# First norm's scale and shift vectors: partial sums on three engines, or a contraction in four column groups of TensorE

## What was changed

The partial sums on VectorE, GpSimd and ScalarE are taken out. VectorE spreads each of the eight columns of cond over 32 columns once (`cond_cols`; QUAD is 32, GROUPS is 4), and this is the stationary operand of float32 matmuls that have the staged ada_w panel (128x256) as the moving one. The eight row tiles of a channel tile go to four groups of 32 output partitions, two to each, in bank 7. ScalarE copies the bank (128x512) to `mod1_rows`, and TensorE sums its partitions as before, now against `quad_first`, a column that is one in the first row of each group of 32 and zero elsewhere. The contraction of a pair is placed among the key products of the pair before it. `mod1_rows` shrinks from 8 to 4 KB a partition, and a pad keeps the addresses behind it.

```diff
@@ -192,7 +185,8 @@
             squares = sb("squares", [P, 2, D], into=a)
-            mod1_rows = sb("mod1_rows", [P, KT, 2 * P], into=a)
+            mod1_rows = sb("mod1_rows", [P, 2, HALF], into=a)
+            mod1_pad = sb("mod1_pad", [P, 2, HALF], into=a)
             keys_stage = sb("keys_stage", [P, 4, UNIT], into=a)
...
@@ -255,6 +249,8 @@
         cond = sb("cond", [P, KT])
+        cond_cols = sb("cond_cols", [P, KT, QUAD])
+        quad_first = sb("quad_first", [P, 1])
         bias1 = sb("bias1", [P, 2, KT])
...
@@ -410,7 +399,7 @@
                     elif before[0] == "mod1":
-                        sp.wait_ge(*mod1_done(before[1], 4 * before[2] + 3))
+                        sp.wait_ge(mod1_acc, 2 * before[1] + before[2] + 1)
                     elif before[:2] == ("mod", SC2):
...
@@ -456,18 +443,8 @@
-            def sum_mod1(kt):
-
-                for k in range(1, KT):
-                    pool.wait_ge(mod1_scaled, KT * MOD1_POOL.index(kt) + k + 1)
-                    if k > 1:
-                        pool.wait_ge(*mod1_done(kt, k - 1))
-                    pool.tensor_tensor(mod1_row(kt), mod1_row(kt), mod1_panel(kt, k), ALU.add).then_inc(mod1_added[1], 1)
-
             for i in range(TT):
                 token_scale(i)
-            for kt in MOD1_POOL:
-                sum_mod1(kt)
             def pool_lows(first, end):
...
@@ -560,14 +537,14 @@
-            def mod1_scale(kt, first=0, end=KT):
-
-                for k in range(first, end):
-                    if k % 4 == 0:
-                        act.wait_ge(*arrived(POS["mod1", kt, k // 4]))
-                    act.activation(mod1_panel(kt, k) if k else mod1_row(kt), mod1_panel(kt, k), ACT.Copy, scale=cond[:, k:k + 1])\
-                        .then_inc(mod1_scaled, 1)
-
+            def read_mod1(u):
+
+                act.wait_ge(mod1_acc, 4 * (u + 1))
+                if u >= 2:
+                    act.wait_ge(mod1_summed, u - 1)
+                act.activation(mod1_rows[:, u % 2, :], bank[SUM_BANK][:, :], ACT.Copy).then_inc(mod1_read, 1)
+
+            read_mod1(0)
             for i in range(3):
...
@@ -576,18 +553,10 @@
                     square(i + 3)
-                if i == TT - 4:
-                    act.wait_ge(cond_done, 1)
-                    mod1_scale(MOD1_POOL[0], 0, 3)
-                if i == TT - 3:
-                    mod1_scale(MOD1_POOL[0], 3, 6)
-                if i == TT - 2:
-                    mod1_scale(MOD1_POOL[0], 6, KT)
             act.wait_ge(setup_done, 1)
             for u in range(1, KEY_UNITS):
-                if u + 1 < KEY_UNITS:
-                    mod1_scale(MOD1_POOL[u])
+                read_mod1(u)
                 weights_hi(W_K01 + u, 1)
...
@@ -797,6 +766,12 @@
             last.then_inc(vec_done, 1)
+            v.reduce_sum(quad_first[:, :], ident[:, 0:P:QUAD], axis=mybir.AxisListType.X)
+            dve.wait_ge(setup_done, 1)
+            dve.wait_ge(cond_done, 1)
+            for k in range(KT):
+                last = v.tensor_scalar(cond_cols[:, k, :], ones[:, 0:QUAD], cond[:, k:k + 1], None, ALU.mult)
+            last.then_inc(cond_cols_done, 1)
...
@@ -813,19 +788,6 @@
                 v.tensor_scalar(x, x, rcol[:, i:i + 1], None, ALU.mult).then_inc(xt_scaled, 1)
-
-            def sum_mod1(kt, ks):
-
-                for k in ks:
-                    if k % 4 == 0:
-                        dve.wait_ge(*arrived(POS["mod1", kt, k // 4]))
-                    if k == 0:
-                        dve.wait_ge(cond_done, 1)
-                        v.tensor_scalar(mod1_row(kt), mod1_panel(kt, 0), cond[:, 0:1], None, ALU.mult).then_inc(mod1_added[0], 1)
-                    else:
-                        dve.wait_ge(*mod1_done(kt, k - 1))
-                        v.scalar_tensor_tensor(mod1_row(kt), mod1_panel(kt, k), cond[:, k:k + 1], mod1_row(kt), ALU.mult, ALU.add)\
-                            .then_inc(mod1_added[0], 1)
...
@@ -869,18 +829,11 @@
                     scale_x(i + 3)
-                if i >= TT - 3:
-                    sum_mod1(2, range(0, 3) if i == TT - 3 else range(3, 6) if i == TT - 2 else range(6, KT))
-            sum_mod1(4, range(4))
             for u in range(1, KEY_UNITS):
                 weights_lo(W_K01 + u, 1)
-                if u + 1 < KEY_UNITS:
-                    sum_mod1(2 * u + 2, range(4, KT))
-                if u + 2 < KEY_UNITS:
-                    sum_mod1(2 * u + 4, range(4))
             add_key_bias(W_K01 + KEY_UNITS - 1)
...
@@ -1181,15 +1134,25 @@
-            def mod1_sums(u):
+            def mod1_rows_acc(u):
                 if u:
-
                     pe.wait_ge(mods1_done, u)
                 for kt in (2 * u, 2 * u + 1):
-                    pe.wait_ge(*mod1_done(kt, KT - 1))
+                    for i in range(2):
+                        pe.wait_ge(*arrived(POS["mod1", kt, i]))
+                        for g in range(GROUPS):
+                            last = mm(bank[SUM_BANK][g * QUAD:(g + 1) * QUAD, (kt % 2) * 2 * P:(kt % 2 + 1) * 2 * P],
+                                      cond_cols[:, GROUPS * i + g, :], mod1_panel(kt, GROUPS * i + g), start=i == 0, stop=i == 1)
+                        last.then_inc(mod1_acc, 1)
+
+            def mod1_sums(u):
+
+                pe.wait_ge(mod1_read, u + 1)
+                for kt in (2 * u, 2 * u + 1):
                     for m in range(2):
-                        last = mm(bank[SUM_BANK][:, KT * m + kt:KT * m + kt + 1], mod1_row(kt)[:, chunk(m)], ones[:, 0:1],
+                        at = (kt % 2) * 2 * P + m * P
+                        last = mm(bank[SUM_BANK][:, KT * m + kt:KT * m + kt + 1], mod1_rows[:, u % 2, at:at + P], quad_first[:, :],
                                   start=True, stop=True)
...
@@ -1215,6 +1178,8 @@
+            pe.wait_ge(cond_cols_done, 1)
+            mod1_rows_acc(0)
             for i in range(TT // 2):
...
@@ -1230,12 +1195,16 @@
             first_keys(0, (1,))
+            mod1_rows_acc(1)
+            first_keys(0, (3,))
             mod1_sums(1)
-            first_keys(0, (3,))
             first_keys(1, (1, 3))
                 wait_split(("w", W_K01 + u))
-                first_keys(2 * u, range(4))
+                first_keys(2 * u, range(3))
+                if u + 1 < KEY_UNITS:
+                    mod1_rows_acc(u + 1)
+                first_keys(2 * u, (3,))
                 if u + 1 < KEY_UNITS:
                 else:

```

More of the change, by code:

```diff
@@ L133, in lows_made @@
     return sum((x in LOW_POOL) == (unit in LOW_POOL) for x in SPLIT_UNITS[:SPLIT_INDEX[unit] + 1])
[L136 to L144, removed]
+QUAD = 32
+GROUPS = P // QUAD
 def token_order(core):
@@ L282, in build @@
         xt_scaled, xt_turned, xt_hi, xt_read = sem("xt_scaled"), sem("xt_turned"), sem("xt_hi"), sem("xt_read")
-        mod1_added, mod1_scaled = [sem("mod1_added_dve"), sem("mod1_added_pool")], sem("mod1_scaled")
+        cond_cols_done, mod1_acc, mod1_read = sem("cond_cols_done"), sem("mod1_acc"), sem("mod1_read")
         mod1_summed, mods1_done, mod_added = sem("mod1_summed"), sem("mods1_done"), sem("mod_added")
@@ L339, in mod1_panel @@
             return staged_unit(p)[:, (k % 4) * 2 * P:(k % 4 + 1) * 2 * P]
[L341 to L346, removed]
         key_bias_rows = [scratch[:, ROPE_SLOTS - 1, 0, :], key_bias_row[:, :]]
@@ L445, in _ @@
             pool.memset(power[:, :], -0.5).then_inc(setup_done, 1)
+            pool.wait_ge(setup_done, 2)
             def inverse_root(into, value):
                 return pool.tensor_tensor(into, value, power[:, 0:into.shape[-1]], ALU.pow)
-            pool.wait_ge(setup_done, 2)
             def token_scale(i):
@@ L858, in take_key_bias @@
                     .then_inc(key_bias_made, 1)
-            sum_mod1(0, range(KT))
-            sum_mod1(1, range(KT))
             for i in range(3):
```

## The computation

```python
cond = silu(c)                                   # (1, 1024)
mod = cond @ ada_w[0] + ada_b[0]                 # (1, 6144)
sh1, sc1, gt1, sh2, sc2, gt2 = split(mod, 6)
h = rms_norm(x, norm_mix_g) * (1.0 + sc1) + sh1
q, k, v, g = split(h @ ret_w_in, [1024, 2048, 4096], axis=-1)
# rotary q and k, retention over 4 heads, norm, silu(g) gate, w_out
x = x + (1.0 + gt1) * y
h = rms_norm(x, norm_mlp_g) * (1.0 + sc2) + sh2
x = x + (1.0 + gt2) * square(relu(h @ w1)) @ w2
out = rms_norm(x, final_norm_g)
```

## Where the time went without the edit

| what | value |
|---|---|
| time, median of 3 (lowest to highest) | 419.16 us (417.16 to 433.52) |
| span of the profiled execution, its slowest core (core 5) | 432.4 us |
| spans of its 8 cores | 407.2 to 432.4 us |
| core 7 of it | 414.9 us at a mean granted clock of 0.959 |
| busy PE / DVE / ACT / POOL (slowest core) | 88% / 78% / 52% / 28% |
| transfers | 104.51 MB, mean 242 GB/s |
| chain that ended last, by engine | PE 32%, issue 30%, DVE 24%, DMA 8% |

### One profiled run, no edit

One profiled execution on the slowest core, in us unless ns is written; L12 is line 12 of the kernel. 1 busy time (PEld: TensorE's weight loads), 2 busy tenths in 40 slices (PEclk: granted clock), 3 DMA queues, 4 the chain that ended last, 5 costly groups with the idle time before them and its releaser, 6 DMA issues.

```text
span 432.4 us, 4715 instructions; the slowest of 8 cores (407.2 to 432.4 us)
## 1 busy us (share of the span) xinstructions
PE 380.8 (88%) x1656; PEld 312.6 (72%) x1656; DVE 339.1 (78%) x408; ACT 226.6 (52%) x330; POOL 119.8 (28%) x91
## 2 busy tenths in 40 slices
PE   0368799999898396999999999999969999999993
PEld 0366588888686274779788888788758888888882
DVE  3799956698969999776899179889488776787764
ACT  1598223114224433845621189676388785966842
POOL 0337430073775995420000227332120000000000
PEclk9979899999899978999999998888868888888888
DMA  7998791322899289899699935899999999997001
GB/s 201 332 328 262 238 307 46 97 71 79 249 308 312 101 244 311 248 331 329 206 294 332 348 107 195 255 327 308 332 336 318 326 331 330 320 319 240 2 0 49
DMA packets 29052, 104.51 MB, mean 242 GB/s; under 512 B 3490, under 2 KB 3618, under 8 KB 28900
## 3 DMA queue, kind: packets, MB, share of 16 engines
q1 hardware_dynamic: 28516, 102.83, 73.7%
q0 software_dynamic: 368, 1.31, 1.0%
q10 hardware_dynamic: 144, 0.07, 0.1%
HBM read 103.67 MB, written 0.52 MB: 241 GB/s over the span
## 4 chain that ended last, share of the span: by engine, by line
PE 32%; issue 30%; DVE 24%; DMA 8%; ACT 3%; POOL 1%; SPq 1%; POOLq 0%; DVEq 0%; ACTq 0%
PE bank L1154 9%; PE bank L1156 8%; PE bank L1155 8%; DVE wsplit L767 8%; DMA stage<-mod_in 5%; PE bank L1339 3%; DMA stage<-xtok_in 3%; DVE gt_sum L897 2%; DVE mod_rows L827 2%; DVE krot L924 1%; DVE scratch L926 1%; DVE scratch L927 1%; DVE krot L925 1%; DVE wsplit L782 1%; DVE key_bias_row L842 1%
## 5 line engine op out<-in xcount | busy, mean ns | idle before, releaser
L541 ACT ACTIVATE wsplit<-stage 128x1024 fp32r<-128x1024 f32 x55 | 57.2, 1057 | 44.0 <-PE bank L1156 26.3
L767 DVE TENSOR_TENSOR wsplit<-stage,wsplit 128x1024 fp32r<-128x1024 f32 x47 | 69.1, 1493 | 10.8 <-ACT wsplit L541 10.7
L1154 PE MATMUL bank<-xt,wsplit 128*128 128x512 f32 x128 | 53.0, 414 | 6.1 <-DVE wsplit L782 2.7
L1155 PE MATMUL bank<-xt,wsplit 128*128 128x512 f32 x128 | 51.5, 402 | 0.0
L1156 PE MATMUL bank<-xt,wsplit 128*128 128x512 f32 x128 | 51.4, 402 | 0.0
L767 DVE TENSOR_TENSOR wsplit<-mlp_stage,wsplit 128x1024 fp32r<-128x1024 f32 x31 | 36.1, 1220 | 7.5 <-ACT wsplit L541 7.5
L477 POOL TENSOR_TENSOR wsplit<-stage,wsplit 128x1024 fp32r<-128x1024 f32 x8 | 21.7, 2718 | 66.5 <-ACT wsplit L541 66.5
L448 POOL TENSOR_TENSOR x_sq<-x_sq,power 128x1 f32<-128x1 f32 x2 | 2.0, 1009 | 127.7 <-DVE x_sq L1086 127.7
L1154 PEld LDWEIGHTS bank<-xt,wsplit 128*128 128x128 f32 x128 | 25.0, 196 | 12.7 <-DVE wsplit L782 3.2
L1154 PE MATMUL bank<-wsplit,h_own 128*128 128x512 f32 x48 | 21.4, 446 | 13.1 <-POOL wsplit L477 6.9
L541 ACT ACTIVATE wsplit<-mlp_stage 128x1024 fp32r<-128x1024 f32 x32 | 32.0, 1052 | 1.7 <-PE bank L1156 1.7
(11 more groups left out here) (196 smaller groups left out, 927.8 us busy)
## 6 DMA issues: line engine op xcount, KB each, us to landing
stage<-weights_in SPq DMA_DIRECT2D x60, 512.0 KB, 9.2
stage<-mod_in SPq DMA_DIRECT2D x34, 512.0 KB, 7.1
mlp_stage<-weights_in SPq DMA_DIRECT2D x32, 512.0 KB, 7.8
rows_stage<-weights_in SPq DMA_DIRECT2D x15, 512.0 KB, 8.2
stage<-xtok_in SPq DMA_DIRECT2D x9, 512.0 KB, 13.7
zt_stage<-weights_in SPq DMA_DIRECT2D x8, 512.0 KB, 10.9
x_stage<-weights_in SPq DMA_DIRECT2D x7, 512.0 KB, 11.3
zt_stage<-mod_in SPq DMA_DIRECT2D x6, 512.0 KB, 13.5
```

Of the source, the lines that this page charges most:

```text
L541: act.activation(split_part(s, 0), staged_unit(p), ACT.Copy).then_inc(hi_made, 1)
L767: return v.tensor_tensor(into, value, high.bitcast(F32), ALU.subtract)
L1154: mm(into, stationary(0), moving(0), start=start, stop=False)
L1155: mm(into, stationary(0), moving(1), start=False, stop=False)
```

## Forecast, written ahead of the run

TensorE was taken as the bound in the key products; 3 us of matmuls plus 1 us for ScalarE's turn less 2 us gained made 2 us slower with overlap: 421 us, range 415 to 429 us.

## Timing with the edit

The edit hardly moved the run time (+0.41%).

| | kernel before | changed kernel |
|---|---|---|
| time, median of 21 runs each | 419.11 us | 420.24 us |
| ratio, with its 95% interval | 1 | 1.0041 [1.0023, 1.0059] |
| core 7 of the profiled execution | 414.9 us | 417.6 us |

The change costs 0.4%: 0.41% of 419.11 us is 1.7 us, small, but clear of the noise. Some runs of either kernel have cores at a lower granted clock and take longer, on the chips of the experiments cores 0 to 3 in every run (mean 0.87 to 0.89, against 0.93 to 0.96 on cores 4 to 7 in all but two), so the ratio leaves such runs out, each time of an experiment is set beside the kernel before on the same chip, and the stage is read from cores 4 to 7. The medians of the table, over all 21 runs, lie 1.1 us apart.

What follows compares the result with a forecast made beforehand.

Steps and rivals of the forecast that it cites:

- both large terms of the forecast's sum: In the key products' stretch: 3 us added by the new matmuls with overlap, 2 us gained from freed engines.
- TensorE is the bound in the key products, and what is added there reaches the end.: First quarter: TensorE busy 9.82 of the 10 us from 50 us; a microsecond added there should reach the end.
- Nothing is won at the start.: First pair: the first square waits 11.47 us for its token tile, so the new contraction falls on an idle TensorE.
- The four column groups run side by side.: New matmuls on TensorE: overlap held likelier, each group having its own output partitions and array columns; 2 us slower in all.
- Twelve rounds of 0.22 us cost 3 us, or 10.6 us without overlap.: 48 new float32 matmuls of 256 columns, about 0.22 us each: 12 rounds about 3 us, one after another 10.6 us.
- The freed engines give back 2 us.: Later three pairs: unloading VectorE, GpSimd and ScalarE gains 2 us, bounded by TensorE's idle 2.6 us and 0.4 us.
- The waits of core 7: TensorE's idle time before the change: 2.6 us for a weight split, 0.4 us for the last low half of x.
- the clock only as the way to a faster kernel: Strongest opposing case: freed engines end all 3 us of idle time, the clock's dip shortens, 415 us; 4% for over 2% faster.
- The turn through ScalarE costs 1 us.: Each pair's 128x512 copy on ScalarE, mostly behind a key product: 0.3 us each, 1 us in all.

## Looking back

### Why the prediction was right in its time, and where its steps missed

The forecast was 421 us, 2 us slower, and the kernel took 420.24 us, 1.7 us slower at a ratio of 1.0041 [1.0023, 1.0059]. The main cause: the contraction is new work on TensorE in the stretch where TensorE bounds the kernel, 5.6 us (three pairs of 1.87 us), and freeing VectorE, GpSimd and ScalarE gave back about 4 us of it. That the number came so close was luck: both large terms of the forecast's sum were too small, by about as much.

- *TensorE is the bound in the key products, and what is added there reaches the end.* Right. Doing the contraction a second time took 441.92 us against 436.25 us on the same chip, 5.67 us for 5.6 us of work (5.2 us of it seen between the last transposes of x and the first key bias sum).
- *Nothing is won at the start.* Right. The first square begins at 14.60 us, 14.68 before, still behind its token tile.
- *The four column groups run side by side.* Right, and nearly in full: all in one group a pair took 7.0 us, in four groups 1.87 us, 3.8 times less, and the kernel with one group took 454.54 us, 1.038 of before. The Trainium skill ("TensorE: Matmul & The Clock Gate", Part 3: Packing small matmuls — row/col tiling) gives 2.38 times for three column tiles of 512 moving columns; this trace agrees in kind, and the overlap here, 3.8 times for four groups, is closer to whole.
- *Twelve rounds of 0.22 us cost 3 us, or 10.6 us without overlap.* Too small, both of them. The rate was read from the float32 score matmuls, "128 in 14.5 us". The trace lists two records for each float32 matmul, so these were 64 matmuls of 0.23 us at 128 moving columns. With 256 columns and no overlap a record measured 0.22 us, as forecast, but a matmul is two of them, 0.44 us; twelve rounds of 0.44 us would be 5.3 us. The Trainium skill ("FP8 and Floating Point Precision", TensorE Precision Notes) counts four passes for true float32. The time agrees: the products of 512 columns, of one record each, follow each other by 0.23 us at a granted clock of 1.00 (starts at 42.55 and 42.78 us in the kernel with one group), which makes one pass of 256 columns an estimated 0.115 us, and 0.44 us is about four of these, though the trace shows two records. The term was 5.6 us and not 3; without overlap it is 21 us (3 x 7.0), and the kernel would have gone past the range, as the one with one group did (1.038 of before, some 435 us).
- *The freed engines give back 2 us.* Also too small, and this hid the error above. In the kernel before with its partial sums cut to 8 columns for the later pairs, the stretch from the last transposes to the first key bias sum fell from 39.8 to 35.4 us, 4.4 us, and the kernel to 433.29 us from 437.84 us. The waits of core 7 were read rightly (in the changed kernel the one for the split of pair 1 fell from 2.6 to 1.2 us), but cores 4 and 5 had waited longer than core 7, 3.1 and 2.7 us for the split and 1.2 and 1.6 us for x, against 2.6 and 0.4 us; over cores 4 to 7 the narrowed sums took 2.7 us off the two waits. What was left out of the sum was the clock: behind its idle time TensorE ran part of the next ten microseconds at the lower level, 1.2 GHz (mean 0.83 on core 6). With ten unused matmuls put into the idle time of the kernel before, the window showed 1.00, and the stretch was 1.7 us shorter. The forecast named the clock only as the way to a faster kernel.
- *The turn through ScalarE costs 1 us.* About half, as a remainder. With the contraction left out the changed kernel's stretch was 36.9 us, 1.5 us over the 35.4 us of narrowed sums; 1.05 us of that are the small matmuls left in. The copy itself ends by the time that the key product in front of the sums does (45.60 us, sums at 45.67).

With the measured terms the sum is 5.6 + 0.5 - 4.4 = 1.7 us: two errors of 2.6 and 2.4 us had cancelled. As the 0.5 us is a remainder, the sum had to come out; what was measured apart is the contraction (5.6 us by the timeline, 5.7 us by leaving it out) and the 4.4 us. The range of 415 to 429 us held.

What stays open: with the idle time filled the stretch gained 1.7 us, but the whole kernel 0.9 us, within its spread; with the contraction left out the stretch was 2.9 us shorter than before, and the mean span of cores 4 to 7 only 1.5 us. Whether a gain here is partly lost again further on wasn't tried.

### What to carry to other kernels

Before a duration is taken from a group of the profile, count how many instructions the program issues there: for float32 matmuls the trace's count was twice the program's, and the price per matmul half of the true one. Work moved to the bounding engine is paid in full there, and engines off the path pay back only the waits that they ended last, and the clock that those waits had cost. So add up the bounding engine's idle time in the stretch and the low clock behind it: that is the most that unloading the others can give. Here, over cores 4 to 7, it was 2.9 + 0.9 us of waits and 1.7 us of low clock, 5.5 us, and 4.4 us came back.

### What was not expected of the hardware

- Float32 matmuls with 32 stationary columns in four groups of array columns overlap 3.8 times (7.0 us to 1.87 us for 16 matmuls, 32 records, of 256 columns), with one instruction stream and no wait between them.
- A single idle stretch cost more than its length. In the kernel before TensorE stood for 2.6 to 3.1 us on cores 1 to 7 ahead of the products of pair 1, and each of them then showed a granted clock of 0.68 to 0.85 in a ten-microsecond window. Core 0 didn't wait there: its fall, to 0.68 from 40 to 50 us, came behind a wait of 2.4 us for x. With 1.2 us of waiting ahead of pair 1, as in the changed kernel, no core's clock fell between 40 and 60 us. When the idle time was filled with unused matmuls, the fall was gone on cores 4 to 7, and the key products up to the first key bias sum took 1.7 us less.
